# Attention scores in three passes on parts of q and k, and the modulation's gate row in two parts

### What does this kernel compute?

```python
# first layer: memory attention, 4 heads of 128 columns, 256 memory rows
sc = einsum('bshd,bmhd->bhsm', mq, mk) * M_HEAD_DIM ** -0.5
pm = softmax(sc, axis=-1)
y_m = einsum('bhsm,bmhd->bshd', pm, mv)

# second layer: differential attention, 4 heads, each with two score matrices over 64 columns
qd = qd.reshape(bsz, seq, 4, 2, 64); kd = kd.reshape(bsz, seq, 4, 2, 64)
# causal scores of both halves with an ALiBi bias, softmax of each,
# first minus lambda times second, times v, then a norm over the head

# modulation: one row of 3 x 1024 values from the condition c
mod = silu(c) @ ada_w + ada_b
shift, scl, gate = split(mod, 3)      # the last third is the gate row
```

### What was edited?

Three places go from float32 matmuls to float32r matmuls on parts.

- Differential attention's q and k are stored as high and low parts. Their evictions become `PartsTile`: ACT writes the rounded high part, DVE computes scaled PSUM minus high part and frees the bank. `scores` runs the three passes for each chunk of 512 keys, the two row halves in turn within a pass.
- Memory attention becomes `MemoryAttention`: ACT rounds k once and q for each unit (`parts_high`, behind the exps of the unit before), DVE subtracts (`parts_low`, behind the maxima of the unit before), and `scores` runs three passes behind the wait on `q_low`.
- The modulation's gate row is rounded by ACT and subtracted by DVE in slot 18, and the sum takes two passes per half against ones of type float32r.

Buffers grow by 16 KB per partition; those behind them move up, and the scratch for GpSimd's DMA descriptors is made smaller. No transfer is added or moved.

```diff
+class PartsTile(GateTile):
...
+    def scalar(self, act, run, s):
+        slot = run.slots[s]
+        wait = self.wait and self.wait(slot.h)
+        if wait:
+            act.wait_ge(*wait)
+        act.activation(self.high(slot.h), run.out(s), ACT.Copy, scale=self.scale).then_inc(run.mapped, 1)
+    def vector(self, dve, run, s):
+        slot = run.slots[s]
+        dve.wait_ge(run.mapped, run.gates.index(s) + 1)
+        dve.scalar_tensor_tensor(out=self.low(slot.h), in0=run.out(s), scalar=self.scale,
+                                 in1=self.high(slot.h).bitcast(F32), op0=ALU.mult,
+                                 op1=ALU.subtract).then_inc(run.free[slot.bank], 1)
...
+class MemoryAttention(Attention):
...
+        self.k_high = core.sb(stack, "mem_k_high", [P, 4, MEM], F32R)
+        self.q_high, self.q_low = core.sem("mem_q_high"), core.sem("mem_q_low")
+    def parts_high(self, act, u):
+        if u == 0:
+            for sem, value in self.needs:
+                act.wait_ge(sem, value)
+            act.copy(self.k_high[:, :, :], self.mk)
+        if u >= 2:
+            act.wait_ge(self.scored, u - 1)
+        act.copy(self.q_parts[:, u % 2, HI, :, :], self.mq[:, :, u * P:(u + 1) * P]).then_inc(self.q_high, 1)
+    def parts_low(self, dve, u):
+        dve.wait_ge(self.q_high, u + 1)
+        if u == 0:
+            dve.tensor_tensor(self.k_low, self.mk, self.k_high[:, :, :].bitcast(F32), ALU.subtract)
+        dve.tensor_tensor(self.q_parts[:, u % 2, LO, :, :], self.mq[:, :, u * P:(u + 1) * P],
+                          self.q_parts[:, u % 2, HI, :, :].bitcast(F32), ALU.subtract).then_inc(self.q_low, 1)
+    def scalar(self, act, s):
+        super().scalar(act, s)
+        if 0 <= s + 1 - self.first < self.n:
+            self.parts_high(act, s + 1 - self.first)
+    def vector(self, dve, s):
+        super().vector(dve, s)
+        if 0 <= s + 1 - self.first < self.n:
+            self.parts_low(dve, s + 1 - self.first)
+    def scores(self, pe, u):
+        pe.wait_ge(self.q_low, u + 1)
+        if u == 0:
+            for sem, value in self.needs:
+                pe.wait_ge(sem, value)
+        if u >= len(self.s_banks):
+            pe.wait_ge(self.maxed, u - len(self.s_banks) + 1)
+            pe.wait_ge(self.exped, u - len(self.s_banks) + 1)
+        for h in range(4):
+            k = {HI: self.k_high[:, h, :], LO: self.k_low[:, h, :]}
+            for n, (a, b) in enumerate(PASSES):
+                last = pe.matmul(self.S_(u)[:, h, :], self.q_parts[:, u % 2, a, h, :], k[b], start=(n == 0), stop=(n == 2))
+        last.then_inc(self.scored, 1)
...
@@ -1838,6 +1915,9 @@
         if s == 0:
             act.wait_ge(self.cond_loaded, 16)
             act.activation(self.cond, self.cond, ACT.Silu).then_inc(self.silued, 1)
+        if s == self.SUM_AT - 1:
+            act.wait_ge(self.weighed, 4 * KT)
+            act.copy(self.high, self.acc_gate).then_inc(self.round_made, 1)
     def tensor(self, pe, s):
         if s == self.SUM_AT:
...
@@ -1845,9 +1925,12 @@
             for j in range(2 * KT):
                 pe.matmul(bank(self.core, 4, 1)[:, j:j + 1], self.acc[:, j * P:(j + 1) * P],
                           self.ones[:, 0:1], start=True, stop=True)
+            pe.wait_ge(self.same_made(), 1)
+            pe.wait_ge(self.rest_made, 1)
             for h in range(2):
-                last = pe.matmul(bank(self.core, 5 + h, 1), self.ones,
-                                 self.acc[:, 2 * D + h * HALF:2 * D + (h + 1) * HALF], start=True, stop=True)
+                half = slice(h * HALF, (h + 1) * HALF)
+                pe.matmul(bank(self.core, 5 + h, 1), self.same, self.high[:, half], start=True, stop=False)
+                last = pe.matmul(bank(self.core, 5 + h, 1), self.same, self.low[:, half], start=False, stop=True)
             last.then_inc(self.summed, 1)
     def vector(self, dve, s):
...
@@ -1864,6 +1947,9 @@
                 dve.wait_ge(self.weighed, m - 3)
                 dve.scalar_tensor_tensor(out=acc, in0=self.w[:, m % 2, :], scalar=self.cond[:, k:k + 1], in1=acc,
                                          op0=ALU.mult, op1=ALU.add).then_inc(self.weighed, 1)
+        if s == self.SUM_AT - 1:
+            dve.wait_ge(self.round_made, 1)
+            dve.tensor_tensor(self.low, self.acc_gate, self.high.bitcast(F32), ALU.subtract).then_inc(self.rest_made, 1)
         if s == self.SUM_AT:
             dve.wait_ge(self.summed, 1)
             dve.tensor_tensor(self.mod[:, :], bank(self.core, 4, 1)[:, 0:2 * KT], self.ada_b[:, 0:2 * KT],
...
@@ -2772,10 +2858,11 @@
             pe.wait_ge(self.maxed, u)
         for c0 in range(0, width, HALF):
             cw = min(HALF, width - c0)
-            for m in range(2):
-                rows = slice(64 * m, 64 * m + 64)
-                last = pe.matmul(bank(self.core, 2 * m)[:, c0:c0 + cw], self.qT[rows, h % 2, t * P:(t + 1) * P],
-                                 self.kT[rows, h % 2, c0:c0 + cw], start=True, stop=True)
+            for n, (a, b) in enumerate(PASSES):
+                for m in range(2):
+                    rows = slice(64 * m, 64 * m + 64)
+                    last = pe.matmul(bank(self.core, 2 * m)[:, c0:c0 + cw], self.qT[rows, h % 2, a, t * P:(t + 1) * P],
+                                     self.kT[rows, h % 2, b, c0:c0 + cw], start=(n == 0), stop=(n == 2))
         last.then_inc(self.scored, 1)
     def turn(self, pe, u):
...
@@ -3502,8 +3592,9 @@
                  for t in range(TT)]
         roots = core.over("roots", [P, 3, HALF], c_at)
         parts = [core.over("sq_parts", [P, HALF], c_at + at, F32R)[:, :] for at in (6144, 8192)]
-        same = core.sb(self.stack, "same", [P, P], F32R)[:, :]
-        self.attention = attention = Attention(core, self.stack, units, self.ident, [core.over("mem_p", [P, 4, 256], c_at + 4096 * i)[:, :, :] for i in range(2)],
+        modulation.same = same = core.sb(self.stack, "same", [P, P], F32R)[:, :]
+        mk_low = core.over("mem_k_low", [P, 4, MEM], self.merged_at, F32R)[:, :, :]
+        self.attention = attention = MemoryAttention(core, self.stack, units, self.ident, self.mq, self.mk, mk_low, [core.over("mem_p", [P, 4, 256], c_at + 4096 * i)[:, :, :] for i in range(2)],
                               [core.over("mem_pT", [P, 1024], c_at + 8192)[:, :]], (2,), 4, (6,))
         self.run = run = Dense(core, w, self.hT, self.tiles,
                                [dilated, self.join, modulation, ssm, mem, turn_mv, attention, self.turn_av],
...
@@ -3585,9 +3676,9 @@
             def head(h, **where):
                 turn, i = (turn_a, 2) if h == 0 else (turn_b, 2 * h - 2)
-                return [MapTile(at(1024, h), ACT.Copy, lambda m: half(kT[:, h % 2, :], m), **where),
-                        MapTile(at(512, h), ACT.Copy, lambda m: half(qT[:, h % 2, :], m),
-                                scale=64 ** -0.5 * 2.0 ** (5 + h), **where),
+                part = lambda a, n: (lambda m: half(a[:, h % 2, n, :], m))
+                return [PartsTile(at(1024, h), part(kT, HI), part(kT, LO), **where),
+                        PartsTile(at(512, h), part(qT, HI), part(qT, LO), scale=64 ** -0.5 * 2.0 ** (5 + h), **where),
                         MapTile(at(1536, h), ACT.Copy, lambda m: ring[:, m, :],
                                 wait=lambda m: turn.wait(i + m), **where)]
```

More of the change, by code:

```diff
@@ L378, in vector, with __init__ @@
         dve.tensor_tensor(self.dst(slot.h), self.dst(slot.h), run.out(s), ALU.mult).then_inc(run.free[slot.bank], 1)
+class PartsTile(GateTile):
+    def __init__(self, view, high, low, wait=None, scale=1.0, **more):
+        super().__init__(view, None, None, **more)
+        self.high, self.low, self.wait, self.scale = high, low, wait, scale
+    def scalar(self, act, run, s):
[10 more added lines that the diff above has]
+                                 op1=ALU.subtract).then_inc(run.free[slot.bank], 1)
 class HeadTile(Tile):
@@ L1808, in __init__ @@
         self.acc = flat[:, 2 * self.PART:2 * self.PART + 3 * D]
+        self.same, self.acc_gate, self.low, self.high, self.same_made = None, self.acc[:, 2 * D:3 * D], *rounded
         self.cond = flat[:, 2 * self.PART + 3 * D:2 * self.PART + 3 * D + KT]
@@ L3478, in prepare @@
         modulation = Modulation(core, room_a, A["c"], by_rows("ada_w"), self.col("ada_b"), A["ada_gate_b"],
-                                self.ones, self.col("norm_gain"), later.mod, later.gate_dram, mergedT[:, 6, :])
+                                self.ones, self.col("norm_gain"), later.mod, later.gate_dram, mergedT[:, 6, :],
+                                (core.over("gate_low", [P, D], a_at + 4 * (2 * 768 + 2 * D), F32R)[:, :],
+                                 core.over("gate_high", [P, D], self.merged_at + 4 * 7 * S, F32R)[:, :],
+                                 lambda: self.run.same_made))
         ssm = SsmMatrices(core, self.stack, A["ssm_prm"], A["ssm_bc"], self.const, later.kept[0:3], later.phase,
```

24 lines of the change are left out of this document (15 added, 9 removed).

### What does the profiler show before the change?

How to read it: one execution, slowest core, us unless ns; L and a number is a source line. 1 busy time by engine, 2 the same in 40 slices (tenths; PEclk the granted TensorE clock), 3 DMA queues, 4 the chain that set the end, 5 groups by cost and what they waited for, 6 DMA issues and landing times.

```text
span 1751.8 us, 22440 instructions
## 1 busy us (share of the span) xinstructions
PE 1722.8 (98%) x8731; PEld 1397.1 (80%) x8731; DVE 914.2 (52%) x1529; ACT 653.5 (37%) x1225; POOL 247.2 (14%) x412
## 2 busy tenths in 40 slices
PE   7999999999999999999999999999999999999998
PEld 6788887778888888878888788888887777777786
DVE  5158878664436744863233222477242545757763
ACT  5234438621324433842113111323313453434731
POOL 3012210188901100000000000490000000000000
PEclk9999999999999999999999999999999999999999
DMA  4121110346232200211111211332703101001132
GB/s 146 50 78 41 44 37 2 119 141 196 85 123 72 61 25 28 79 34 50 50 54 39 88 43 30 109 132 79 162 25 101 47 25 37 25 25 49 43 128 107
DMA packets 148485, 122.94 MB, mean 70 GB/s; under 512 B 10572, under 2 KB 134043, under 8 KB 147739
## 3 DMA queue, kind: packets, MB, share of 16 engines
q1 hardware_dynamic: 148378, 121.49, 22.9%
HBM read 108.21 MB, written 13.26 MB: 69 GB/s over the span
## 4 chain that ended last, share of the span: by engine, by line
PE 91%; DVE 5%; ACT 2%; issue 2%; DMA 1%; SPq 0%; DVEq 0%; ACTq 0%
PE psum L91 59%; PE psum L309 8%; PE psum L79 7%; PE psum L981 2%; PE psum L956 2%; PE psum L2777 2%; PE psum L967 2%; PE psum L2808 2%; PE psum L2791 1%; PE psum L1790 1%; PE psum L781 1%; PE psum L1513 1%; ACT p L1085 1%; DVE roots L434 0%; PE psum L415 0%
## 5 line engine op out<-in xcount | busy, mean ns | idle before, releaser
L91 PE MATMUL psum<-hT,w_parts 128*128 128x512 f32 x3360 | 794.2, 392 | 4.0 <-ACT hT L690 2.4
L91 PEld LDWEIGHTS psum<-hT,w_parts 128*128 128x128 f32 x3360 | 627.3, 188 | 140.6 <-issue 5.5
L252 DVE TENSOR_TENSOR w_parts<-w_raw,w_parts 128x1024 fp32r<-128x1024 f32 x88 | 110.3, 1253 | 363.9 <-ACT w_parts L241 363.9
L91 PE MATMUL psum<-h2T,w_parts 128*128 128x512 f32 x1248 | 297.1, 394 | 0.0
L91 PEld LDWEIGHTS psum<-h2T,w_parts 128*128 128x128 f32 x1248 | 230.8, 188 | 48.3 <-issue 1.7
L1548 ACT ACTIVATE gate<-psum,cols 128x512 f32<-128x512 f32 x48 | 33.0, 688 | 284.3 <-PE psum L79 284.3
L79 PE MATMUL psum<-y_high,wp_parts 128*128 128x512 f32 x384 | 128.8, 395 | 0.3 <-DVE ya_low L1606 0.3
L241 ACT CAST w_parts<-w_raw 128x1024 fp32r<-128x1024 f32 x88 | 91.6, 1041 | 21.8 <-DMA w_raw<-w_in 17.2
L79 PEld LDWEIGHTS psum<-y_high,wp_parts 128*128 128x128 f32 x384 | 72.0, 188 | 18.8 <-DVE ya_low L1606 1.6
L309 PE MATMUL psum<-w_parts,y_parts 128*128 128x512 f32 x360 | 82.6, 390 | 0.6 <-DVE w_parts L302 0.6
L434 DVE RECIPROCAL x<-x 128x512 f32<-128x512 f32 x24 | 80.3, 3344 | 0.0
(11 more groups left out here) (378 smaller groups left out, 2271.2 us busy)
## 6 DMA issues: line engine op xcount, KB each, us to landing
w_raw<-w_in SPq DMA_DIRECT2D x188, 256.0 KB, 3.4
middle_a<-ada_w SPq DMA_DIRECT2D x32, 384.0 KB, 3.8
w_raw<-w_out SPq DMA_DIRECT2D x16, 512.0 KB, 3.8
qkT<-x SPq DMA_DIRECT2D x8, 512.0 KB, 7.0
w_raw<-m_w_kv SPq DMA_DIRECT2D x16, 256.0 KB, 3.2
base<-x SPq DMA_DIRECT2D x8, 512.0 KB, 4.0
x_kept<-x_ring SPq DMA_DIRECT2D x8, 512.0 KB, 3.4
base<-x_kept SPq DMA_DIRECT2D x8, 512.0 KB, 3.5
```

What stands on the lines that cost most here:

```text
L91: last = pe.matmul(out, lhs(a, k), rhs(b, k), start=(n == 0), stop=(n == len(SLOT) - 1))
L252: dve.tensor_tensor(self.parts[:, u, LO, :, :], self.raw[:, :, :], self.parts[:, u, HI, :, :].bitcast(F32), ALU.subtract).then_inc(self.lo ...
```

### How long did it take before?

| | us |
|---|---|
| median of the 3 timed runs | 1753.31 |
| range of the runs | 1753.15 to 1753.87 |
| the profiled execution, its own time | 1753.49 |
| its span, first to last instruction | 1751.8 |
| mean granted TensorE clock | 0.997 |

### What was expected?

TensorE, busy 98%, was taken to bound the kernel, so waits before it count in full. Memory +9.4, evictions +7.0, sliding window +0.65 and gate row -0.8 gave +16.3 on 1753.3: 1769.6 us, range 1761 to 1778.

### What happened to the run time?

The kernel now needs 1.2% more time.

| | before | after |
|---|---|---|
| median of the runs | 1753.5 us (1753.2 to 1753.9) | 1774.15 us (1773.3 to 1778.4) |
| ratio, with its 95% interval | 1 | 1.0121 [1.0109, 1.0133] |
| span of the profiled execution | 1751.8 us | 1776.7 us |
| mean granted clock of that span | 0.997 | 0.991 |

The change makes the kernel 20.6 us slower at the median. The forecast was 1769.6, with a range of 1761 to 1778, so the median lies inside the range, 4.5 us above the forecast. The profiled execution after is the longest of its four (1778.4 with what lies around the span) and has the lowest clock; the other three ran at 0.994 to 0.995. So its own difference, 24.9 us, holds some 4 us more than the median's.

A forecast was written before the change was run, and what follows sets the result against it.

The forecast's parts named there:

- Single-bank evictions and their savings: Differential q and k evictions: the bank waits for DVE's late subtract; +7.0 us net of savings, +0.65 beside sliding-window attention.
- sliding window: Head 0's parts beside sliding-window attention: in slot 21 the subtract pushes the first unit's maxima, +0.65 us.
- savings and 128-key losses: Differential attention's scores: shorter passes remaining on the path save 2.7 us; 128-key chunks outside stalls lose 0.3.
- The sign that the prediction gave: TensorE idle 2.4 to 2.8 us before line 91 in three places behind diff_k or diff_q evictions, released by DVE.
- rival (c): Differential scores: row halves no longer run beside each other in float32r, each step doubles; 1791.6 us, chance 0.06.
- 128-key price: Differential scores of 128 keys: 0.115 us a step taken, losing 0.13 per chunk; bounds nothing and 0.43 lost.
- Memory attention: Copy and subtract for each unit delay store, move, scaling and transposes; +9.4 us over the units.
- Gate row: Modulation's gate row: four records in about 1.8 us become four passes of 0.228, 0.8 us less; copy and subtract hidden.
- a granted clock below 1 after 36 us: Sign that the forecast is wrong, tied to the rival in which the clock falls in new idle places.
- Rival (d): Clock falls in the new idle places of 2.4 to 2.8 us, three falls; 1779.5 us, chance 0.05.
- (a): Whole kernel faster: parts are ready in time and only the matmul savings count; 1745.7 us, chance 0.05.
- (b): Only memory attention stalls, evictions do not; 1757.4 us, chance 0.06.

The follow-up runs named there:

- second profile of before: The kernel before, unchanged, profiled once more: 1754.32 us, one run.
- part alone: Kernel after with only differential attention kept in parts, 1764.07 us; in the memory attention table, only memory attention kept in parts, 1764.49 us.
- idle places filled: Kernel after plus 8, 5 and 7 unread matmul passes in TensorE's three longest idle places: 1771.57 us.
- subtracts turned round: Kernel after with DVE taking the PartsTile subtract ahead of the next weights' subtract: 1761.45 us.
- the kernel with its halves apart: Kernel after with differential attention's scores running three passes of one row half, then three of the other: 1774.63 us.
- the kernel with memory's parts early: Kernel after with memory attention's q parts for units 1 to 7 made earlier on ACT and DVE: 1766.26 us.

### Why was the prediction right, and where it was not?

**Single-bank evictions and their savings.** Predicted +7.0 and +0.65. The table gives the shift against the second profile of before, counted from 1359 us on; the middle columns are the kernel with this part alone and the one with filled idle places.

| up to (us in before) | predicted, this step | part alone | idle places filled | subtracts turned round |
|---|---|---|---|---|
| 1381, sliding window | +0.65 | +0.58 | +0.57 | -0.01 |
| 1448, head 1's k, last slot | +2.8 | +2.89 | +2.85 | +0.77 |
| 1462, head 1's q, first and last | +0.33, +1.84 | +2.14 | +2.10 | +0.09 |
| 1501, head 2's k | 0, +0.8 | +0.32 | +0.33 | +0.34 |
| 1530, head 2's q | +0.57 | -0.01 | -0.03 | -0.64 |
| 1564, head 3's k | +2.38 | +2.46 | +2.17 | +0.15 |
| 1583, head 3's q | +0.75 | +1.95 | +0.58 | -0.48 |
| 1646, the end of them | 0 | -1.40 | -1.41 | -1.43 |
| savings and 128-key losses, over all rows | -2.7, +0.3 | | | |
| sum | +7.7 | +8.9 | +7.2 | -1.2 |

The rows from 1462 us on hold the savings of the passes too, which the prediction gives as one term. The last slots came as worked out: 2.8, 1.8 and 2.3 us of idle time at line 91, each ended by DVE. The sum by the mechanism was +7.65 and the trace without clock falls gives +7.2. The part alone has a clock fall at 1574 us of its own time (1.4 us of the row of head 3's q). With DVE's two subtracts turned round the sum is 7.2 + 1.2 = 8.4 lower: the stalls go, the savings stay. The sign that the prediction gave, idle places of 2.4 to 2.8 us in three places, was worded against its own terms (2.8, 1.84, 2.38) and came as the terms have it; two more, of 0.4 and 0.8 us, stand at head 2's q and head 3's q (0.57 and 0.75 predicted).

**Scores.** 1024 keys: 1.59 us on the chain for 1.92. Lines of after's chain:
```profile
1566.86 0.48 PE psum L2864 x6
...
1626.04 1.59 PE psum L2864 x12
```
The halves run beside each other in float32r as well, so rival (c) falls. The 128-key price was unknown; I took +0.13. It is 0.48 against 0.42 on the chain of before, +0.06, between the two bounds; the second and the third pair in it start 0.111 us apart, in all eight such chunks. The Trainium skill's estimate of 0.107 us for the weight load, page "TensorE: Matmul & The Clock Gate", section "LDWEIGHTS (loading the stationary operand)", is close to that spacing. The Trainium skill, same page, section "Part 3: Packing small matmuls — row/col tiling", holds that matmuls start and end strictly in program order; the kernel with its halves apart doesn't agree, if the inference above holds.

**Memory attention.** Predicted +9.4; the part alone shows +11.7 (part alone against the second profile of before, up to 678 us), of which 1.7 is the clock at 607. By unit:

| | unit 0 and 1 | 2 | 3 | 4 | 5 | 6 | 7 |
|---|---|---|---|---|---|---|---|
| predicted | +2.55, +0.1 | +1.8 | +0.7 | +1.8 | +0.7 | +1.8 | 0 |
| part alone | +4.3, 1.7 of it clock; +0.2 | +1.85 | +0.8 | +1.85 | +0.8 | +1.85 | 0 |

Every term is within 0.1 us but for the clock. What is predicted step by step from the earlier trace rows is seen again in the chain above.

**Gate row.** Predicted -0.8, measured -0.2 alone, with an interval of 1.6 us either way: nothing to tell. The traces confirm the term. The chain of before, then that of the kernel with the subtracts turned round, whose clock stayed full there too:
```profile
450.13 1.82 PE psum L1849 x4
```
```profile
450.00 0.34 PE psum L1936
...
451.04 5.49 PE psum L91 x24
```
The four passes hold TensorE for 451.04 - 450.00 = 1.04 us in place of 1.82, 0.78 less. The starts of the dense matmuls agree: from 446 to 454 us this kernel gains 0.75 us on the first profile of before, and so does the kernel with memory's parts early. (By the records the next dense matmul starts at 451.39 in before, 1.40 us behind the first of the four; but the 24 dense matmuls of that slot then last 0.36 us longer than in the other kernel, so that start comes too early to measure by.) In after the clock was at the lower level and the passes took 1.93 on the chain.

**The sum and the rivals.** +16.3 was predicted, 1769.6. By the traces without falls it is 7.2 + 10.0 - 0.8 = 16.4; the median is +20.6. The 4.2 us between are, by an estimate from the mean clocks, the clock: three of the four runs of after were at 0.994 to 0.995 where before's profiled execution had 0.997, and 0.0025 of 1774 us is 4.4. That the median still lies in the range is the width of the range and not foresight: none of its terms is for the clock, and "a granted clock below 1 after 36 us" stands in the prediction as a sign of being wrong. The sign came, together with the waits. Rival (d), at 0.05, had the mechanism and too much of it: it put 3.3 us on each of three falls as an alternative to the forecast, while what comes is 1.7 to 3.4 on top of it, at the first scores in six of the seven traces, and at the others in some. It should have been a term of the sum. The Trainium skill, page "TensorE: Matmul & The Clock Gate", section "Why this matters for your kernels", warns only of idle gaps longer than any of these; here idle places of 1.8 to 2.8 us were enough. Rivals (a) and (b) fall: the bodies don't hide the subtract in five places of six, and memory attention carries only half.

### What carries over to other kernels?

A result that TensorE waits for must stand in its producer's list ahead of work that is wanted later, above all ahead of work that has to wait itself; count from the trace how long the producer sat idle before, not how busy it is. When an edit adds a step to a handoff, look for the operation next to it in program order that has slack, and exchange the two: here two such exchanges were worth 22 us, and with two more the change gains 0.3% where it had lost 1.2%. Price a new idle place of TensorE above its own length, since the granted clock may fall behind it.

### What was not expected of the hardware?

- TensorE ran float32r matmuls of the two row halves two by two even with three of one half ahead of three of the other in its list: 1.60 us for twelve of 512 columns, 1.59 when they alternate, where twelve one after another would be 0.228 x 12 = 2.7. Which two run together is inferred.
- The granted clock fell to half (1.2 GHz) in or behind idle places of 1.8 to 2.8 us. The same idle place (1.82 us at 264 us) had a fall in one profile of before and none in the other, so a single trace doesn't tell whether a fall belongs to a change.
- Matmuls that nobody reads, put into three idle places, went with a median 2.6 us lower.
- A start in the record of a matmul can come earlier than TensorE is free for it: behind four float32 records of the gate row it was 0.4 us early. The chain, or the starts of many matmuls, give the cost.
